# The spatial gating unit moved to the middle of the mixing, and the first products of the output projection placed among the last attention items

**Trace summary.** The page is one execution under the profiler, slowest core; times in us unless marked ns, Lnnn a source line. Parts: engine busy times, 40 slices in busy tenths (PEclk is TensorE's granted clock), DMA queues, the critical chain, the costliest instruction groups (busy, mean ns, idle before and its releaser), DMA issues.

```text
span 3588.6 us, 58554 instructions; the slowest of 8 cores (3573.3 to 3588.6 us)
## 1 busy us (share of the span) xinstructions
PE 3515.2 (98%) x22708; PEld 2146.9 (60%) x22708; DVE 1384.8 (39%) x2536; ACT 681.9 (19%) x1278; POOL 291.0 (8%) x559
## 2 busy tenths in 40 slices
PE   6999999999999999999999999998999999999999
PEld 3666666666667444444444465665666666666666
DVE  3434333333332334333323322666644343333333
ACT  3211000000365000101000155553430000000000
POOL 0100000000000111021111000000000000000000
PEclk9999999999999999999999999999999999999999
DMA  6745535353644676478675577453454435353435
GB/s 149 124 80 95 107 56 95 59 92 56 131 120 95 116 121 104 85 119 134 112 126 89 94 175 176 114 134 82 101 110 74 81 61 94 62 88 68 80 60 131
DMA packets 139835, 363.25 MB, mean 101 GB/s; under 512 B 38032, under 2 KB 66064, under 8 KB 116528
## 3 DMA queue, kind: packets, MB, share of 16 engines
q0 software_dynamic: 78912, 278.96, 45.6%
q1 hardware_dynamic: 60656, 80.55, 7.2%
HBM read 604.93 MB, written 33.46 MB: 178 GB/s over the span
## 4 chain that ended last, share of the span: by engine, by line
PE 93%; DMA 3%; DVE 1%; issue 1%; ACT 1%; SPq 0%; DVEq 0%; ACTq 0%; POOL 0%; POOLq 0%
PE ps L618 51%; PE ps L644 25%; PE ps L1861 3%; PE ps L1411 3%; PE ps L1370 2%; PE ps L937 2%; PE ps L906 2%; PE ps L521 1%; DMA arena<-w1d 1%; DMA arena<-xpT 1%; PE ps L1711 1%; PE ps L1390 1%; DMA arena<-w1gu 1%; PE ps L1727 0%; PE ps L1737 0%
## 5 line engine op out<-in xcount | busy, mean ns | idle before, releaser
L618 PE MATMUL ps<-arena 128*128 128x347 bf16 (+2 forms) x11264 | 1868.4, 329 | 6.7 <-DMA arena<-w1gu 4.9
L618 PEld LDWEIGHTS ps<-arena 128*128 128x128 bf16 x11264 | 1102.3, 98 | 758.2 <-issue 10.9
L644 PE MATMUL ps<-arena 128*128 128x347 bf16 (+2 forms) x5632 | 951.7, 329 | 5.0 <-DMA arena<-w1d 3.5
L644 PEld LDWEIGHTS ps<-arena 128*128 128x128 bf16 x5632 | 549.9, 98 | 381.0 <-issue 12.2
L718 DVE SCALAR_TENSOR_TENSOR arena<-ps,arena 128x347 f32<-128x347 f32 (+2 forms) x768 | 431.8, 563 | 536.4 <-PE ps L644 536.2
L668 ACT ACTIVATE arena<-arena 128x347 f32<-128x347 f32 (+2 forms) x352 | 185.4, 527 | 2269.5 <-DVE arena L703 2269.3
L703 DVE TENSOR_TENSOR arena<-ps,arena 128x347 f32<-128x347 f32 (+2 forms) x352 | 198.0, 562 | 720.0 <-PE ps L618 714.4
L708 DVE TENSOR_TENSOR arena<-arena,ps 128x347 bf16<-128x347 f32 (+2 forms) x352 | 197.1, 560 | 291.9 <-PE ps L618 289.0
L705 DVE TENSOR_TENSOR arena<-arena 128x347 f32<-128x347 f32 (+2 forms) x352 | 198.4, 564 | 271.9 <-ACT arena L668 271.9
L535 ACT ACTIVATE arena<-arena 128x347 bf16<-128x347 f32 (+5 forms) x339 | 172.0, 522 | 190.0 <-DVE arena L1597 72.9
L521 PE MATMUL ps<-arena 128*128 128x347 bf16 (+3 forms) x339 | 110.1, 343 | 40.8 <-ACT arena L535 38.5
(11 more groups left out here) (179 smaller groups left out, 1393.4 us busy)
## 6 DMA issues: line engine op xcount, KB each, us to landing
arena<-w1gu POOLq DMA_DIRECT2D x88, 1024.0 KB, 8.8
arena<-w2gu POOLq DMA_DIRECT2D x44, 1024.0 KB, 8.0
arena<-win POOLq DMA_DIRECT2D x36, 1024.0 KB, 9.2
arena<-w1d POOLq DMA_DIRECT2D x128, 256.0 KB, 5.4
arena<-ctile POOLq DMA_DIRECT2D x80, 256.0 KB, 6.1
arena<-w2d POOLq DMA_DIRECT2D x64, 256.0 KB, 4.7
arena<-w1d POOLq DMA_DIRECT2D x64, 192.0 KB, 4.4
hscr<-arena SPq DMA_DIRECT2D x16, 520.0 KB, 5.9
```

Source lines behind the costliest of these rows:

```text
L618: m = e.matmul(ps[:, :n], lhsT=self.WP[q % 4][:, k * NCH + ko, :], rhs=XN[:, ko, t0:t0 + n], start=(ko == 0), stop=(ko == NCH - 1))
L644: m = e.matmul(ps[:, :n], lhsT=WD[d % 4][:, k, :], rhs=ACTB[:, k, t0:t0 + n], start=(k == 0), stop=(k == gn - 1))
```

**Timings so far.**

- time, median of 2 runs: 4015.32 us (3864.76 to 4165.89)
- profiled execution: 3590.13 us
- its span, slowest core (all: 3573.3 to 3588.6): 3588.6 us
- PE busy: 3515.2 us (98%)
- DVE busy: 1384.8 us (39%)
- ACT busy: 681.9 us (19%)
- chain that ended last, share of PE: 93%

**Task.**

```python
h = x + 0.5 * _swiglu(_rms(x, g_ffn1), w1_gate, w1_up, w1_down)      # D 2048, D_FF 5632
z = _rms(h, g_mix) @ w_in                                            # 2048 -> 4608
qa, ka, va, u, v, qm = jnp.split(z, IN_SPLITS, axis=-1)              # 8 heads of 128; 4 groups; 4 memory heads
qa, ka, qm = per-head _rms of each; v = _rms(v per group, g_sgu)
oa = _combine([_dilated_prompt(qa, ka, va, win, dil, rel_bias) for win, dil in ((128, 1), (512, 4), (2048, 16))])
mixed = einsum('gts,bnsgc->bntgc', tril(w_s), v in chunks of 128) + b_s
ob = u * mixed                                                       # the gating unit
om = _mem_attend(qm, mk, mv)
cat = concat([_rms(oa, ga), _rms(ob, gb), _rms(om, gm)])             # 16 chunks of 128: 0-7, 8-11, 12-15
h = h + cat @ w_out
y = h + 0.5 * _swiglu(_rms(h, g_ffn2), w2_gate, w2_up, w2_down)
```

**Change tried.** The plan takes the w, u and mix groups ahead of z group 24 instead of behind z group 39. The attention items are dealt out anew: 20 beside the z groups 16 to 23, 12 beside w and u, 33 beside the z groups 24 to 39, and 20 behind them. Among those last 20 stand 15 groups of the output projection, all the ob groups of slices 0 to 4; before, ob groups stood behind the attention only, those of slice 0 directly, those of slice 1 behind the last squares, the others beside their oa. The squares of the gating unit's chunks are summed earlier, and those of attention heads 0 to 5 later. The norm of chunks on DVE (cv) and the scaling of heads (cg) come one slot behind their square sums, and the end of an attention half on ACT and DVE one item later (lag 10 and 14). The buffers of w move to places that are free at that time, with waits to match. The three banks that w begins with now also hold for z groups 24 to 39.

```diff
-        al = at(r_off)
+        al = at(r_off + 6 * TP)
         self.zsv = al([8, 256], F32)
+        al = at(a_off + 4 * (T // 2))
         self.vtok = [al([8, 256], BF16) for _ in range(2)]
+        al = at(a_off + 11 * (T // 2))
         self.zsq = al([256], F32)
...
-                for s in (8, 9, 10, 11, 16, 17, 4, 0, 5, 1, 6, 2, 7, 3, 14, 15, 12, 13):
+                for s in (8, 9, 10, 11, 16, 17, 4, 0, 5, 1, 14, 15, 12, 13, 6, 2, 7, 3):
...
+        def add_squares():
+            nonlocal before, behind
+            for name, k in behind:
+                plan.append((name, k))
+            behind = []
+            for k in before:
+                plan.append(("cs", k))
+                if k < 24 and k % 4 == 3:
+                    plan.append(("cn", k // 4))
+                    behind.append(("cv", k // 4))
+                if k >= 24 and k % 6 == 5:
+                    behind.append(("cg", (k - 24) // 6))
+            before = []
...
-        for i in range(40):
-            plan.append(("z", i))
+        for i in range(24):
+            z_slot(i)
...
             if i >= 16:
                 att(3 if i % 2 == 0 else 2)
...
         for v in range(24):
             plan.append(("w", v) if v < 16 else ("u", v - 16))
...
-            slot_squares(0 if v < 3 else 1 if v < 16 else 3 if v == 16 else 2)
+            add_squares()
+            before = take_squares(1 if 3 <= v < 15 else 0)
             att(v % 2)
...
-        att(1)
-        plan.append(("mix", 3))
-        for k in range(8):
-            slot_squares(0 if k < 2 else 2)
-            att(1)
-        slot_squares(0)
-        att(84)
+        for i in range(24, 40):
+            if i == 24:
+                plan.append(("mix", 3))
+            taken = take_squares(1 if 26 <= i < 38 else 0)
+            z_slot(i)
+            add_squares()
+            before = taken
+            att(1 if i < 28 else 2 if i < 30 or i % 2 else 3)
+        for j in range(20):
+            if j < 2:
+                plan.append(("st", 38 + j))
+            if j < 3:
+                plan.append(("zn", 37 + j))
+            add_squares()
+            before = take_squares(2 if 2 <= j < 11 else 0)
+            att(1)
+            if 4 <= j < 19:
+                plan.append(("ob", j - 4))
+        att(85)
...
+            elif kind == "ob":
+                if i == 0:
+                    self.banks.use = [0, 1, 2]
+                self.out_group(e, i // 3, i % 3, "ob", range(8, 16))
...
-            for half, lag in ((0, 9), (1, 13)):
+            for half, lag in ((0, 10), (1, 14)):
...
     def out_pe(self, e):
-        self.banks.use = [0, 1, 2]
-        for ti in range(3):
-            self.out_group(e, 0, ti, "ob", range(8, 16))
         e.wait_ge(self.half_set, 16)
...
         self.late_pe(e)
-        for ti in range(3):
-            self.out_group(e, 1, ti, "ob", range(8, 16))
         for m in range(16):
             for ti in range(3):
                 if m == 0 and ti == 0:
                     e.wait_ge(self.catg_set, 6)
-                if m >= 2:
+                if m >= 5:
                     self.out_group(e, m, ti, "ob", range(8, 16))
                 self.out_group(e, m, ti, "oa", range(0, 8))
```

More of the change, by code:

```diff
@@ L240, in layout @@
         assert al.off <= free_off
-        al = at(r_off)
+        al = at(r_off + 6 * TP)
         self.zsv = al([8, 256], F32)
+        assert al.off <= r_off + 8 * TP
+        al = at(a_off + 4 * (T // 2))
         self.vtok = [al([8, 256], BF16) for _ in range(2)]
+        assert al.off <= a_off + 8 * (T // 2)
+        al = at(a_off + 11 * (T // 2))
         self.zsq = al([256], F32)
         self.ssv = al([16], F32)
-        assert al.off <= r_off + 5 * TP
+        assert al.off <= a_off + 12 * (T // 2)
         al = at(r_off + 6 * TP)
@@ L1273, in att, with take_squares, z_slot @@
             nonlocal done
-            for t in range(done, min(done + n, 84)):
+            for t in range(done, min(done + n, 85)):
                 plan.append(("a", t))
-            done = min(done + n, 84)
+            done = min(done + n, 85)
+        before, behind, squares = [], [], 0
+        def add_squares():
[11 more added lines that the diff above has]
+            before = []
+        def take_squares(now):
+            nonlocal before, squares
+            taken = list(range(squares, min(42, squares + now)))
+            for k in taken:
+                plan.append(("cq", k))
+            squares += len(taken)
+            return taken
+        def z_slot(i):
+            plan.append(("z", i))
+            if i not in (24, 25) and i >= 2:
+                plan.append(("st", i - 2))
+            if i not in (24, 25, 26) and i >= 3:
+                plan.append(("zn", i - 3))
         for v in range(32):
@@ L1293, in mix_plan @@
                 att(3 if i % 2 == 0 else 2)
[L1294 to L1316, removed]
         for v in range(24):
@@ L1320, in mix_plan @@
             if v < 2:
-                plan.append(("st", 38 + v))
+                plan.append(("st", 22 + v))
             if v < 3:
-                plan.append(("zn", 37 + v))
-            slot_squares(0 if v < 3 else 1 if v < 16 else 3 if v == 16 else 2)
+                plan.append(("zn", 21 + v))
+            add_squares()
+            before = take_squares(1 if 3 <= v < 15 else 0)
             att(v % 2)
@@ L1329, in mix_plan @@
                 plan.append(("mix", (v - 19) // 2))
-        assert squares == 30
-        att(1)
-        plan.append(("mix", 3))
-        for k in range(8):
-            slot_squares(0 if k < 2 else 2)
+        for i in range(24, 40):
[13 more added lines that the diff above has]
+            before = take_squares(2 if 2 <= j < 11 else 0)
             att(1)
-        slot_squares(0)
-        att(84)
+            if 4 <= j < 19:
+                plan.append(("ob", j - 4))
+        att(85)
         assert squares == 42
@@ L1341, in early_square @@
     def early_square(self, k):
[L1343 to L1347, removed]
+        if k < 24:
+            return (12 if k < 12 else 8) + k % 4, k % 12 // 4
+        return (k - 24) % 6, (k - 24) // 6
     def square_group(self, k):
         ti = self.early_square(k)[1]
-        return (("cm", ti), "sma", 512) if k < 12 else (("ca", ti), "smd", 1024) if k < 30 else (("cb", ti), "sma", 512)
+        return (("cm", ti), "sma", 512) if k < 12 else (("cb", ti), "sma", 512) if k < 24 else (("ca", ti), "smd", 1024)
     def mix_pe(self, e):
+        self.rstd_user = {}
         XN = self.RB
@@ L1419, in mix_pe @@
                 self.rstd_no["sz", i] = self.n_rstd
+                self.rstd_user[self.n_rstd] = (self.zn_set, i + 1)
                 self.n_rstd += 1
+            elif kind == "ob":
+                if i == 0:
+                    self.banks.use = [0, 1, 2]
+                self.out_group(e, i // 3, i % 3, "ob", range(8, 16))
             elif kind == "ms":
@@ L1452, in mix_pe, with rstd_free @@
                     if by == "sma":
+                        self.rstd_user[self.n_rstd] = (self.catn_set, ti + (1 if i < 12 else 4))
                         self.rstd_no[label] = self.n_rstd
                         self.n_rstd += 1
+    def rstd_free(self, e, label):
+        k = self.rstd_no[label] - 3
+        if k in self.rstd_user:
+            used, count = self.rstd_user[k]
+            e.wait_ge(used, count)
     def mix_act(self, e):
@@ L1471, in mix_act @@
             elif kind == "w":
+                if i == 0:
+                    e.wait_ge(self.wt_set, 1)
+                    e.wait_ge(self.psum_full, self.banks.full["mo", 7])
                 if i in (8, 12):
@@ L1486, in mix_act @@
             elif kind == "st":
-                self.rstd_act(e, ("sz", i), 512, self.zn_set)
+                self.rstd_free(e, ("sz", i))
+                self.rstd_act(e, ("sz", i), 512, None)
             elif kind == "ms":
@@ L1513, in mix_act @@
                     e.wait_ge(self.cats_set, 1)
-                if i == 30:
+                if i == 12:
                     e.wait_ge(self.catb_set, 8)
+                    e.wait_ge(self.cats_set, 2)
                 if c < 6:
@@ L1523, in mix_act @@
                 r = self.rstd[k % 3][:, :n]
[L1524 to L1527, removed]
+                self.rstd_free(e, label)
                 e.wait_ge(self.psum_full, self.banks.full[label])
@@ L1537, in mix_dve @@
         e.wait_ge(self.smp_out, 16)
-        e.tensor_copy(out=self.CAT[:, :, TP:T], in_=self.CATS).then_inc(self.cats_set, 1)
+        e.tensor_copy(out=self.CAT[:, 12:16, TP:T], in_=self.CATS[:, 12:16, :]).then_inc(self.cats_set, 1)
         e.wait_ge(self.psum_full, self.banks.full["rsx"])
@@ L1568, in mix_dve @@
                     for j in range(6):
-                        e.wait_ge(self.zn_out[j], 16 * sum(1 for k, it in enumerate(items) if it[0] == "K" and k % 6 == j))
-                    e.wait_ge(self.zn_set, 40)
```

(28 more changed lines are left out.)

**After the run.** The edit cost 0.56% of the run time.

Median of the changed kernel 3627.04 us (18 runs, 3604.87 to 4249.37), of the kernel before 3737.7 us (17 runs, 3590.28 to 4199.48). In some executions of either kernel the cores of one die get a lower clock and take some per cent longer; the ratio is taken without them. It is 1.0056, 95% interval 1.0031 to 1.0081: 20 us of 3590. The profiled execution took 3611.29 us (before 3590.13).

The account below looks back on a forecast made before the run. TensorE was taken to bound the kernel nearly everywhere. Of 19 us idle time and 6 us clock, 3 us would stay; 22 less 7 us at the bare end gave 15 us gained (0.4%): 4000 us, between 3820 and 4160.

Parts of the forecast that it names:

- bare end: Behind the last attention item: three ob groups over the last half and three over the last scaling gone, 4.3 + 3.5 us, some 7 idle.
- The change removes the cause: Last attention items: TensorE's 16.2 us wait for squares, made by ScalarE behind the attention's exponentials, loses its cause.
- 22 us won: Mixing's second half: 19 us of TensorE idle time and 6 us of clock within reach, 3 us expected to stay.
- the 19 that I counted as within reach: TensorE idle time in the mixing's second half, beside z groups, u groups and attention items, counted as winnable: 19 us.
- The projection groups beside the last attention items: Last twenty attention items: a group of eight products, 1.4 us each, or other work keeps TensorE busy while DVE and ScalarE finish.
- The norm on DVE one item later: Last twenty attention items: the norm on DVE no longer stands before the next scores; no separate size given.
- Three banks for z groups 24 to 39: Three shared banks, not four: 0.7 us DVE wait in each of 16 slots; with squares still holding TensorE at the end, 4025 us.

**Why the prediction was wrong.**

The forecast was 15 us faster: some 22 us of idle time and low clock won back, 7 us lost at a bare end, and nothing for waits that the new order makes. The kernel became 0.56% slower (0.31% to 0.81%), 16.4 us in the mixing and projection.

- **Main cause, missed altogether: the loads of heads 4 to 7 came late.** The issuing queue works in order, and a head's values and bias stand in it behind the store of that head's keys, which waits for the keys' norm. The new plan moved those z groups (the products that make queries and keys) behind the gating unit and dealt the attention closer to them. So the load of head 6 was first issued 10.9 us before its scores could start, where it had been 23.9 us, and had landed 17.5 us after that issue. TensorE stood 14.4 us in three waits on the slowest core. With the loads of heads 4 to 7 issued one head earlier the waits were gone, mixing and projection fell from 491.6 to 477.1 us (before the change 475.2), and the time was level with the kernel before (ratio 1.0018, 0.9996 to 1.0039). That is 14.5 us beside a loss of 16.4. The kernel before with just two loads held back took 3619.07 us, its mixing and projection 23.8 us more. I took the change in the plan for a matter of TensorE, DVE and ScalarE, and never asked when each transfer would now be issued against when it was needed. The diff does not touch the loads of the heads, and that hid them.

- **"The change removes the cause" of the wait for squares: right that it falls, wrong about what does it.** It fell from 16.2 to 5.6 us on the slowest cores. But with the projection groups put back behind the attention it was 5.5 us as well. What reduced it is the rest of the new plan, not the groups that should fill the gaps. Which part of it, when the squares are taken or how the attention items are spaced, was not tried.

- **"22 us won" failed even with the loads in time.** Up to the last attention products TensorE then idled 24.1 us, before 27.3 us: 3 us less, of the 19 that I counted as within reach. In place of the squares stood small waits of the same plan (core 4): 4.1 us in three waits at the first scores of heads 4 to 6, whose query norms come just ahead of them; 3.5 us for the one bank of square sums, which DVE empties behind other work; 3.1 and 2.2 us for banks that a score pass or a z pass holds. The step that failed is the count of idle time as free to take: I summed the old waits and gave the new order none but the end.

- **The projection groups beside the last attention items won 1 to 3 us there, and did not fill the gaps.** Put back behind the attention they left the idle time up to there at 35.3 against 35.2 us with late loads, and at 25.6 against 24.1 us with early ones. With the groups moved mixing and projection was 4.8 us longer (late loads) and 3.1 us longer (early loads), each from one execution, and that loss is not where they went but where they had stood: the bare end.

- **The bare end: forecast 7 us, all idle; measured some 6 us, half of it clock.** The 7 us were the sum of 4.3 and 3.5, which is 7.8, and the 4.3 us for three groups had some lower clock in them; at full clock three take 3.75 us. The idle time behind the last attention products was 3.9 us, against 0.9 us with the groups put back. And TensorE came out of these waits at a granted clock of 0.50, the lower level: the first 32 products took 7.05 to 7.77 us by core, which take 4.8 us at full clock. Idle time and clock together made that part 6.1 us longer for its work than with the groups put back. The Trainium skill ("TensorE: Matmul & The Clock Gate", section on what is actually happening) has the gate set by how busy the engine has been lately, with 1.2 GHz as the level of an idle one. The trace agrees: the granted clock was 1.00 in the last products ahead of the two waits, 0.50 in the first 3 us behind them and 1.00 again 6 us behind them. So the size came out about right by luck: the idle time was over-counted and the clock behind it was not counted.

- **The norm on DVE one item later was forecast to clear the way for the next scores.** It still stands in front of them: in the kernel with early loads a norm pass took 2.04 us on DVE, and the scores behind it kept TensorE waiting 2.03 us. The scaling of heads moved the same way, and with it DVE's copy out of the single square bank. TensorE waited 3.5 to 5.0 us for that copy where it had waited none before. That the delay by one slot causes this is read from the order of the work; it was not tried alone.

- **Three banks for z groups 24 to 39,** my strongest way to the other side, was forecast at one DVE pass of 0.7 us in each of 16 slots, 11 us. The waits behind a z pass or a score pass are 2.2 and 3.1 us, four in all, and 2.0 us of them are the norm's of above. So it had the sign of the outcome by luck: the banks cost a few us at most, and the loads made the loss.

- **The time itself,** 4000 us in a range of 3820 to 4160, does not hold the measured 3627.04 us. It was the median of the two timed runs of before (3864.76 and 4165.89) less 15 us, though the profiled execution of the same kernel stood at 3590. Of 17 runs of that kernel six lie at 3590 to 3594 us, and the centre of the range belonged there.

**What to carry to other kernels.**

When a plan moves compute in time, list every transfer whose issue hangs on a moved step, by the queue that issues it in order, and compare issue plus landing with the first use; a diff that touches no transfer can still make them late. Here the cure was to issue a load as its buffer came free, and not behind the store of the same head's keys. Before moving products into gaps, ask what they cover in the place that they leave, price the products behind the new pause at the lower clock as well, and count the waits of the new order as well as those of the old.

**What was not expected of the hardware.**

A wait costs more than its length. Where two late loads were added to the kernel before, TensorE stood 19.7 us on average for them, the idle time rose by 18.3 us and mixing and projection by 23.8 us: 0.3 us of slower products for each us of idle time. In the changed kernel against the one with early loads it is 11.2 us of idle time and 14.5 us of length, the same share.

The lower clock does not end with the wait. From 2490 to 2520 us of the changed kernel TensorE was busy 9.95, 6.72 and 7.84 of each 10 us, and the granted clock was 0.72, 0.79 and 0.70. And two waits of 2.0 and 1.7 us, close together at the end of the attention, were followed by 0.50 in the next 3 us and 0.67 in the 3 us behind them, though the products there were densely packed.
